# A gated short-convolution and retention encoder: two plain gate tiles a layer instead of four, and the splits of h's combinations in two groups

## The chip, the cores and the metric

The kernel runs on one core of one Trainium2 chip. The metric is the device time of one execution in microseconds (us), as the median of a few runs. Everything is computed in float32 accuracy.

## What is computed

The reference runs a small encoder step of two layers over 1088 rows: 1024 rows of new streams and 64 rows of running streams, each 1024 wide. Cut to what matters here:

```
h = rmsnorm(x, g)
p = h @ w_in            # 1024 -> 9216 columns: hc|B|C|zA|q|k|v|zR|gA|gR
a = ((b * conv3(c * hc)) * silu(z_a)) @ w_a
o = retention(rotary(q), rotary(k), v), head-normed, * silu(z_r)
r = o @ w_r
x = x + (sigmoid(g_a) * a + sigmoid(g_r) * r) @ w_o
```

The change is inside `p = h @ w_in`: in the way in which the 2048 columns of gA and gR are computed, and in the order of the preparation for it.

## The kernel before

**Layout.** h stands transposed on chip: 128 partitions are 128 input features, and the free axis holds the 1088 rows (COLS). A column tile of w_in is 128 output columns by 1024 inputs, handled as eight pieces of 128 inputs (k). To keep float32 accuracy every operand is split into a high part (rounded to the fp32r format that the matrix engine reads) and a low part (the rest), and a product is three matmuls: high by high, low by high, high by low. The engines are called PE (TensorE), DVE (VectorE), ACT (ScalarE) and POOL (GpSimd); SP (SyncE) issues the DMAs. Each runs its own program in order, and semaphores tie them together.

**Two ways to compute a column tile.** The first is plain: `gate_unit` (L1574) computes one tile of 128 columns with 8 k x 3 parts x 4 blocks of 272 rows = 96 matmuls (L1597). Its weights are loaded to w_raw and split by POOL in `split` (L664: L680 makes w_hi, L682 w_lo). Before the change the first NG = 4 tiles of a layer (gA 0, gR 0, gA 1, gR 1) go this way. DVE multiplies the result by the row norms rs in `gate_first` (L1148: L1158, L1159), ACT takes the sigmoid in its own `gate_first` (L807: L809), and SP stores it.

The second is a pair: two column tiles together form a 2 x 2 block problem (two halves of the inputs, two halves of the rows), solved with seven products in place of eight (Strassen's scheme in Winograd's form). `product` (L1602) is one of them: 4 k x 3 parts x 2 blocks of 272 rows = 24 matmuls (L1608), so a pair is 168. `pair` (L1613) runs them in the order M1, M2, M5, M6, M3, M7, M4. PAIRS lists the pairs of a layer: 34 before, the last six of them gate pairs (G, m = 2 to 7).

**What a pair's products read.** M1, M2 and M3 read the blocks B11, B21, B22 of h itself; M5, M6, M7 and M4 read T1, T2, T3 and T4, sums and differences of these blocks, made once a layer. For k = 0 to 3: SP loads two tiles of x (`load_xs`, L414) from DRAM, ACT scales one (`scale_xs`, L796: L800), DVE forms the combinations in the order T1, T3, T2, T4 (`combine_t`, L1127: L1134, L1135, L1137, L1139; the semaphore t_added counts them), ACT writes their high parts (`high_t`, L802: L805) and DVE their low parts (`low_t`, L1141: L1145; t_ready counts the k). The load of k = 2 waits for the combinations of k = 0, that of k = 3 for those of k = 1.

**What prepares the weights of a pair.** POOL forms sums of the weights and the low parts for M1, M2, M5, M6 (`prepare_first` L693, `prepare_second` L708: L691, L702, L705, L714, L717). ACT writes all seven high parts (`high_w` L811: L828), and DVE the low parts for M3, M7, M4 (`low_w` L1162: L1166). The high parts of a layer's first pair lie in memory that the gate units' weights use, so they wait for those units: M1's and M2's for the last but one, M5's and M6's for the last.

**What takes the products away.** ACT copies a region of PSUM out to snap (`take` L831: L838) behind M1, M5, M6 and M7, and DVE adds (L1178). M6 starts over in the region in which M1 and M2 lie, so PE waits for the copy of M1 ahead of M6. In the first pair of a layer that copy also waits for all 16 combinations, as snap shares memory with xs.

**Order at the head of a layer.** The orders are written out by hand. PE: NG gate units, then the pairs. DVE before: for each k combinations, low parts (four), then the scaling of gate k. ACT before: scale xs 0 and 1, copy rs (in layer 0 the copy comes first), then highs of k = 0, gate 0, highs of k = 1, scale xs 2, gate 1, highs of k = 2, scale xs 3, M1 and M2, highs of k = 3, gate 2, the other weight highs, gate 3, then the copies of pair 0. The first pair starts when the gates before the last are scaled and M1's weights are split; M2 waits for the last gate; M5 waits for t_ready of all four k. POOL: splits of the units, then the pairs. SP: xs 0, xs 1, pair 0, units 2 and 3, xs 2, gate 0's store, xs 3, gate 1's store, pair 1, the other stores.

Of the kernel before, what the change touches and what calls it, by code (L numbers as in the profile page):

```python
# [43 lines left out]

NG = 4
PAIRS = [(kind, m) for m in range(KT) for kind in "AB"] + [(kind, h) for h in range(HEADS) for kind in "VZK"] \
    + [("G", m) for m in range(NG // 2, KT)]
NP = len(PAIRS)  # L50
# [8 lines left out]
M1, M2, M5, M6, M3, M7, M4 = range(7)  # L59
B11, B21, T1_, T2_, B22, T3_, T4_ = range(7)  # L60
# [54 lines left out]
def build(nc, x_prompt, x_sample, state_conv, state_ret, norm_g, w_in, conv_w, w_a, w_r, w_o, final_g,  # L115
          rope_c, head_c, ident_c, y_prompt, y_sample, conv_p, ret_p, conv_s, ret_s, x_keep):
    with ExitStack() as ctx:
# [204 lines left out]
        xs_scaled, t_added, t_high, t_ready = sem("xs_scaled"), sem("t_added"), sem("t_high"), sem("t_ready")  # L322
# [431 lines left out]
        def _(act):  # L754
# [41 lines left out]
            def scale_xs(l, k):  # L796
                b = 1 - k % 2
                act.wait_ge(xs_loaded[b], 32 * (2 * l + k // 2 + 1))
                m = PG + l * KT + k
                do(xs[b][0][:, :], xs[b][0][:, :], ACT.Copy, scale=par[:, m:m + 1]).then_inc(xs_scaled, 1)  # L800

            def high_t(l, k):  # L802
                for i, order in ((T1_, 1), (T3_, 2), (T2_, 3), (T4_, 4)):
                    act.wait_ge(t_added, 16 * l + 4 * k + order)
                    do(t_hi[i][:, k, :], t_raw[i][:, k, :], ACT.Copy).then_inc(t_high, 1)  # L805

            def gate_first(l, i):  # L807
                act.wait_ge(g_scaled, 16 * l + i + 1)
                do(XB[i % 2], XB[i % 2], ACT.Sigmoid).then_inc(out_act, 1)  # L809

            def high_w(l, n, j):  # L811

                g = l * NP + n
                src = {M1: (0, 0), M2: (0, 1), M4: (1, 1)}.get(j)
                if n == 0:
                    if j < 4:
                        act.wait_ge(unit_done, l * NU + (U_G + NG - 1 if j < 2 else U_G + NG))
                    else:
                        act.wait_ge(t_added, 16 * l + 12)
                else:  # L820
                    act.wait_ge(product_done, 7 * (g - 1) + j + 1)
                if src is not None:
                    act.wait_ge(pair_loaded[n % 2], 32 * pair_count(l, n))
                    a = w_pair[n % 2][:, src[0], 4 * src[1]:4 * src[1] + 4, :]
                else:
                    act.wait_ge(s_added, 4 * g + {M5: 1, M6: 2, M3: 3, M7: 4}[j])
                    a = (sA if j in (M5, M3) else sB)[:, :, :]
                do(s_hi[j][:, :, :], a, ACT.Copy).then_inc(s_high, 1)  # L828
# [93 lines left out]
            for l in range(LAYERS):  # L922
                if l == 0:
                    for k in range(KT):
                        high_h(0, k, x[:, k, :])
                        if k in (1, 3):
                            square_rows(NCH - 1 + k // 2)
                else:
                    scale_xs(l, 0)
                copy_rstd(l)  # L930
                if l == 0:
                    scale_xs(l, 0)
                scale_xs(l, 1)
                high_t(l, 0)
                gate_first(l, 0)
                high_t(l, 1)
                scale_xs(l, 2)
                gate_first(l, 1)
                high_t(l, 2)
                scale_xs(l, 3)  # L940
                high_w(l, 0, M1)
                high_w(l, 0, M2)
                high_t(l, 3)
                for i in range(2, NG - 1):
                    gate_first(l, i)
                for j in (M5, M6, M3, M7, M4):
                    high_w(l, 0, j)
                for i in range(max(2, NG - 1), NG):
                    gate_first(l, i)
                for n in range(NP):  # L950
                    more = n + 1 < NP
                    if n and PAIRS[n - 1][0] != "A":
# [99 lines left out]
            l = LAYERS - 1  # L1052
# [28 lines left out]
        def _(dve):  # L1081
# [56 lines left out]
                dve.wait_ge(t_added, 16 * l + 4 * k + 3)  # L1138
                stt(t4, x21, gain, t2, ALU.mult, ALU.subtract).then_inc(t_added, 1)  # L1139

            def low_t(l, k):  # L1141
                dve.wait_ge(t_added, 16 * l + 4 * k + 4)
                for order, i in enumerate((T1_, T3_, T2_, T4_)):
                    dve.wait_ge(t_high, 16 * l + 4 * k + order + 1)
                    r = tt(t_lo[i][:, k, :], t_raw[i][:, k, :], t_hi[i][:, k, :].bitcast(F32), ALU.subtract)  # L1145
                r.then_inc(t_ready, 1)

            def gate_first(l, i):  # L1148

                j = i % 2  # L1150
                dve.wait_ge(unit_done, l * NU + U_G + i + 1)
                dve.wait_ge(rstd_copied, 2 * (l + 1))
                if i >= 2:
                    dve.wait_ge(g0_stored[j], 16 * (NG // 2 * l + i // 2))
                elif l:
                    dve.wait_ge(x_stored[KT - 2 + j], 16 * (l + 1))
                b0, b3 = G_BANKS[j][0], G_BANKS[j][3]
                tt(parts(XB[j][:, 0:3 * PART]), ps[:, b0:b0 + 3, 0:PART], parts(rs[:, 0:3 * PART]), ALU.mult)  # L1158
                i = tt(XB[j][:, 3 * PART:COLS], ps[:, b3, 0:PART], rs[:, 3 * PART:COLS], ALU.mult)  # L1159
                i.then_inc(g_scaled, 1)  # L1160
# [155 lines left out]
            for l in range(LAYERS):  # L1316
# [13 lines left out]
                for k in range(4):  # L1330
                    if k:
                        combine_t(l, k)
                    low_t(l, k)
                    gate_first(l, k)
                for j in (M3, M7, M4):
                    low_w(l, 0, j)
                for n in range(NP):
                    more = n + 1 < NP
# [104 lines left out]
                for m in range(KT):  # L1443
                    dve.wait_ge(unit_done, l * NU + U_R + m + 1)
                    dve.wait_ge(gr_loaded[m % 2], 16 * (l * (KT // 2) + m // 2 + 1))
                    for psum, cols in slot_pieces(m % 2):
                        i = tt(cols(XB[m % 2]), psum, cols(XB[m % 2]), ALU.mult)
# [36 lines left out]
            l = LAYERS - 1  # L1484
# [51 lines left out]
        def _(pe):  # L1536
# [76 lines left out]
            def pair(l, n):  # L1613
                g = l * NP + n
                if n == 0:
                    pe.wait_ge(g_scaled, 16 * l + NG - 1)
                if g:
                    pe.wait_ge(combined, 4 * g - 1)
                    pe.wait_ge(snapped, 4 * g)
                pe.wait_ge(s_low_pool, 4 * g + 1)  # L1620
                product(l, n, M1)
                if n == 0:
                    pe.wait_ge(g_scaled, 16 * l + NG)
                pe.wait_ge(s_low_pool, 4 * g + 2)
                product(l, n, M2)
                pe.wait_ge(s_low_pool, 4 * g + 3)
                pe.wait_ge(t_ready, 4 * (l + 1))
                product(l, n, M5)
                pe.wait_ge(s_low_pool, 4 * g + 4)
                pe.wait_ge(snapped, 4 * g + 1)  # L1630
                product(l, n, M6)
                pe.wait_ge(s_low_dve, 3 * g + 1)
                pe.wait_ge(snapped, 4 * g + 2)
                product(l, n, M3)
                pe.wait_ge(s_low_dve, 3 * g + 2)
                pe.wait_ge(snapped, 4 * g + 3)
                product(l, n, M7)
                pe.wait_ge(s_low_dve, 3 * g + 3)
                if g:
                    pe.wait_ge(combined, 4 * g)  # L1640
                product(l, n, M4)
# [326 lines left out]
```

## Time and profile before

| | |
|---|---|
| median of 3 runs | 2302.12 us (2302.1 to 2303.01) |
| the profiled execution | 2303.73 us |
| its span, first to last instruction | 2301.9 us |
| PE busy | 2280.5 us, 99% |
| DVE, ACT, POOL busy | 60%, 38%, 39% |
| DMA | 128 GB/s on average |

The profile is one execution, taken by the hardware profiler; times are microseconds from the span's start. A row of a timeline gives the start, the length, the engine, the line of the kernel, the operation, output<-input and a count (x4: four such operations merged). In brackets stands the idle time of the engine ahead of it, and what ended it. Operations of one engine overlap a little at their ends, so the distance between the starts of two neighbours is a few hundredths shorter than the length shown.

### The profile page before, as it was taken

To read this page: it belongs to the slowest core of one execution; us is meant where nothing else is said; L and a number is where in the kernel's file an instruction comes from. 1 tells how busy PE (TensorE), PEld (TensorE's weight loads), DVE (VectorE), ACT (ScalarE), POOL (GpSimd) and SP (SyncE) were. 2 spreads that over 40 slices of the span, in tenths; PEclk is the share of its full clock that TensorE was granted. 3 is DMA by queue.
4 is the path that set the end of the run, shared out by engine and by line. 5 is a ranking of instruction groups with operands and counts; after the bars stand their busy time and mean duration, and the time that the engine had idled before them with its cause. 6 is when DMAs were issued, how large, how long until landed. Compare 5 with 4: busy or idle time off the path is not lost.

```text
span 2301.9 us, 40644 instructions
## 1 busy us (share of the span) xinstructions
PE 2280.5 (99%) x17005; PEld 2259.7 (98%) x17005; DVE 1378.5 (60%) x1486; ACT 869.6 (38%) x1366; POOL 902.9 (39%) x603
## 2 busy tenths in 40 slices
PE   7999999999999999999999999999999999999998
PEld 7999999999999999999999999999999999999998
DVE  6776777556663565643476776774566526556334
ACT  6433333344444444322233333334334444333133
POOL 3555665566555300000046556554665551000000
PEclk9999999999999999999999999999999999999999
DMA  8222122234333565554452221223343326656444
GB/s 299 85 73 67 49 75 65 76 124 133 128 102 113 200 215 192 186 165 124 134 172 75 66 64 59 66 65 115 124 134 112 99 94 231 226 196 199 124 151 133
DMA packets 260519, 294.06 MB, mean 128 GB/s; under 512 B 9032, under 2 KB 218224, under 8 KB 260336
## 3 DMA queue, kind: packets, MB, share of 16 engines
q1 hardware_dynamic: 260176, 291.40, 39.1%
q8 instruction: 135, 2.21, 0.4%
q14 instruction: 48, 0.39, 0.1%
q10 hardware_dynamic: 160, 0.05, 0.0%
HBM read 206.84 MB, written 84.57 MB: 127 GB/s over the span
## 4 chain that ended last, share of the span: by engine, by line
PE 93%; issue 2%; DVE 1%; POOL 1%; ACT 1%; DMA 1%; SPq 0%; DVEq 0%; ACTq 0%; POOLq 0%
PE ps L1608 61%; PE ps L1650 21%; PE ps L1869 3%; PE ps L1597 2%; PE ps L1659 1%; PE ps L1658 1%; PE ps L1657 1%; PE ps L1699 1%; PE ps L1754 1%; PE ps L1688 1%; POOL s_lo L691 0%; SPq L517 0%; DVE t_lo L1145 0%; DMA xs<-x_keep 0%; PE ps L1670 0%
## 5 line engine op out<-in xcount | busy, mean ns | idle before, releaser
L1608 PE MATMUL ps<-t_hi,s_lo 128*128 128x272 f32 x3808 | 788.1, 288 | 0.0
L1608 PE MATMUL ps<-t_hi,s_hi 128*128 128x272 f32 x3808 | 787.4, 288 | 0.5 <-ACT snap L838 0.5
L1608 PE MATMUL ps<-t_lo,s_hi 128*128 128x272 f32 x3808 | 785.0, 288 | 0.0
L1608 PEld LDWEIGHTS ps<-t_hi,s_hi 128*128 128x128 f32 x3808 | 598.7, 188 | 0.9 <-issue 0.9
L1608 PEld LDWEIGHTS ps<-t_lo,s_hi 128*128 128x128 f32 x3808 | 598.5, 189 | 0.0
L1608 PEld LDWEIGHTS ps<-t_hi,s_lo 128*128 128x128 f32 x3808 | 594.4, 189 | 0.0
L1178 DVE TENSOR_TENSOR e<-ps,snap 128x544 f32<-128x544 f32 x272 | 196.0, 723 | 518.1 <-PE ps L1608 390.8
L691 POOL TENSOR_TENSOR s_lo<-w_pair,s_hi 128x512 fp32r<-128x512 f32 x136 | 230.2, 1692 | 322.9 <-ACT s_hi L828 322.9
L838 ACT ACTIVATE snap<-ps 128x544 f32<-128x544 f32 x272 | 169.1, 622 | 433.3 <-PE ps L1608 432.9
L828 ACT ACTIVATE s_hi<-w_pair 128x512 fp32r<-128x512 f32 x204 | 127.5, 628 | 168.9 <-PE ps L1608 167.2
L702 POOL TENSOR_TENSOR sA<-w_pair 128x512 f32<-128x512 f32 x68 | 89.2, 1311 | 219.9 <-DVE s_lo L1166 219.9
L725 POOL TENSOR_TENSOR power<-means,neg_half 128x4 f32<-128x4 f32 (+1 forms) x24 | 22.5, 939 | 325.9 <-DVE means L1274 325.9
L828 ACT ACTIVATE s_hi<-sA 128x512 fp32r<-128x512 f32 x136 | 85.4, 628 | 139.2 <-PE ps L1608 74.5
L882 ACT ACTIVATE w_hi<-w_raw 128x1024 fp32r<-128x1024 f32 x52 | 55.1, 1060 | 201.4 <-PE ps L1650 65.4
L680 POOL TENSOR_TENSOR w_hi<-w_raw,zero 128x1024 fp32r<-128x1024 f32 x12 | 22.9, 1909 | 258.9 <-PE ps L1650 178.6
L705 POOL TENSOR_TENSOR sB<-sA,w_pair 128x512 f32<-128x512 f32 x68 | 113.7, 1672 | 0.0
L714 POOL TENSOR_TENSOR sA<-w_pair,sB 128x512 f32<-128x512 f32 x68 | 109.0, 1603 | 5.3
L691 POOL TENSOR_TENSOR s_lo<-sA,s_hi 128x512 fp32r<-128x512 f32 x68 | 96.2, 1415 | 36.5 <-ACT s_hi L828 36.5
L1182 DVE SCALAR_TENSOR_TENSOR X<-U,par,X 128x1024 f32<-128x1024 f32 x64 | 95.5, 1531 | 13.8 <-ACT X L856 13.3
L691 POOL TENSOR_TENSOR s_lo<-sB,s_hi 128x512 fp32r<-128x512 f32 x68 | 96.3, 1417 | 8.1 <-ACT s_hi L828 8.0
L717 POOL TENSOR_TENSOR sB<-w_pair 128x512 f32<-128x512 f32 x68 | 94.4, 1389 | 5.3
L1650 PE MATMUL ps<-prod_hi,w_hi 128*128 128x384 f32 (+1 forms) x384 | 88.9, 339 | 0.0
(242 smaller groups left out, 3715.8 us busy)
## 6 DMA issues: line engine op xcount, KB each, us to landing
w_pair<-in_w_in_dram SPq DMA_DIRECT2D x136, 512.0 KB, 5.1
w_raw<-in_w_o_dram SPq DMA_DIRECT2D x24, 512.0 KB, 5.2
xs<-x_keep SPq DMA_DIRECT2D x16, 544.0 KB, 6.3
prod_keep<-e SPq DMA_DIRECT2D x16, 544.0 KB, 2.7
v_keep<-e SPq DMA_DIRECT2D x16, 544.0 KB, 6.9
z_keep<-e SPq DMA_DIRECT2D x16, 544.0 KB, 3.7
prod_raw<-prod_keep SPq DMA_DIRECT2D x16, 544.0 KB, 6.3
vT<-v_keep SPq DMA_DIRECT2D x16, 544.0 KB, 7.5
```

The source lines that it names most:

```text
L691: tt(s_lo[j][:, :, :], src, s_hi[j][:, :, :].bitcast(F32), ALU.subtract).then_inc(s_low_pool, 1)
L702: tt(sA[:, :, :], quadrant(l, n, 1, 0), quadrant(l, n, 1, 1), ALU.add).then_inc(s_added, 1)
L705: tt(sB[:, :, :], sA[:, :, :], quadrant(l, n, 0, 0), ALU.subtract).then_inc(s_added, 1)
L714: tt(sA[:, :, :], quadrant(l, n, 0, 1), sB[:, :, :], ALU.subtract).then_inc(s_added, 1)
L717: tt(sB[:, :, :], quadrant(l, n, 0, 0), quadrant(l, n, 1, 0), ALU.subtract).then_inc(s_added, 1)
L828: do(s_hi[j][:, :, :], a, ACT.Copy).then_inc(s_high, 1)
L838: do(parts(snap[i][:, :]), region((0, 4, 0, 0)[i]), ACT.Copy).then_inc(snapped, 1)
L1178: tt(parts(out), psum, kept_part, ALU.add).then_inc(combined, 1)
L1182: i = stt(X1[:, out:out + n], U[:, u - back:u - back + n], par[:, w:w + 1], X1[:, out:out + n], ALU.mult, ALU.add)
L1608: i = mm(ps[:, r + p, 0:PART], s[j][:, k, :], b[operand][:, k, p * PART:(p + 1) * PART], start=(FRESH[j] and k == 0 and t == 0), stop=(k = ...
L1650: i = mm(ps[:, 3 * slot_ + c, 0:cn], w[u % 2][:, k * P:(k + 1) * P], b[:, c * THIRD:c * THIRD + cn], start=(k == 0 and t == 0), stop=(k == ...
L1869: j = mm(ps[:, b, 0:n], w[u % 2][:, k * P:(k + 1) * P], src[:, a:a + n], start=(k == 0 and t == 0), stop=(k == KT - 1 and t == 2))
```

## The change

NG becomes 2: the tiles gA 1 and gR 1 are no longer plain gate units; they become one more pair (G, 1), in front of the other G pairs, so that a layer has 35 pairs. The high and low splits of T1 to T4 are done in two groups, by the product that reads them: T1 and T2 ("early", for M5 and M6) for all four k, then T3 and T4 ("late", for M7 and M4). Between the early ones ACT makes the high parts of the first weights (M1, M2, M5, M6), and both ACT and DVE put M3's among the late ones. M5 now waits for the early group alone, M7 for the late one. On DVE the scaling of gate 0 stands ahead of the early lows of k = 0, that of gate 1 ahead of those of k = 2. In layer 0 the scaling of xs 0 on ACT moves ahead of the copy of rs.

```diff
--- before.py
+++ after.py
@@ -44,7 +44,7 @@
 
 
 
-NG = 4
+NG = 2
 PAIRS = [(kind, m) for m in range(KT) for kind in "AB"] + [(kind, h) for h in range(HEADS) for kind in "VZK"] \
     + [("G", m) for m in range(NG // 2, KT)]
 NP = len(PAIRS)
@@ -799,8 +799,8 @@
                 m = PG + l * KT + k
                 do(xs[b][0][:, :], xs[b][0][:, :], ACT.Copy, scale=par[:, m:m + 1]).then_inc(xs_scaled, 1)
 
-            def high_t(l, k):
-                for i, order in ((T1_, 1), (T3_, 2), (T2_, 3), (T4_, 4)):
+            def high_t(l, k, early):
+                for i, order in ((T1_, 1), (T2_, 3)) if early else ((T3_, 2), (T4_, 4)):
                     act.wait_ge(t_added, 16 * l + 4 * k + order)
                     do(t_hi[i][:, k, :], t_raw[i][:, k, :], ACT.Copy).then_inc(t_high, 1)
 
@@ -925,28 +925,27 @@
                         high_h(0, k, x[:, k, :])
                         if k in (1, 3):
                             square_rows(NCH - 1 + k // 2)
-                else:
-                    scale_xs(l, 0)
+                scale_xs(l, 0)
                 copy_rstd(l)
-                if l == 0:
-                    scale_xs(l, 0)
                 scale_xs(l, 1)
-                high_t(l, 0)
+                high_t(l, 0, True)
                 gate_first(l, 0)
-                high_t(l, 1)
+                high_w(l, 0, M1)
+                high_t(l, 1, True)
                 scale_xs(l, 2)
+                high_w(l, 0, M2)
+                high_t(l, 2, True)
+                scale_xs(l, 3)
                 gate_first(l, 1)
-                high_t(l, 2)
-                scale_xs(l, 3)
-                high_w(l, 0, M1)
-                high_w(l, 0, M2)
-                high_t(l, 3)
-                for i in range(2, NG - 1):
-                    gate_first(l, i)
-                for j in (M5, M6, M3, M7, M4):
+                high_w(l, 0, M5)
+                high_t(l, 3, True)
+                high_w(l, 0, M6)
+                for k in range(4):
+                    high_t(l, k, False)
+                    if k == 0:
+                        high_w(l, 0, M3)
+                for j in (M7, M4):
                     high_w(l, 0, j)
-                for i in range(max(2, NG - 1), NG):
-                    gate_first(l, i)
                 for n in range(NP):
                     more = n + 1 < NP
                     if n and PAIRS[n - 1][0] != "A":
@@ -1138,10 +1137,10 @@
                 dve.wait_ge(t_added, 16 * l + 4 * k + 3)
                 stt(t4, x21, gain, t2, ALU.mult, ALU.subtract).then_inc(t_added, 1)
 
-            def low_t(l, k):
+            def low_t(l, k, early):
                 dve.wait_ge(t_added, 16 * l + 4 * k + 4)
-                for order, i in enumerate((T1_, T3_, T2_, T4_)):
-                    dve.wait_ge(t_high, 16 * l + 4 * k + order + 1)
+                for order, i in enumerate((T1_, T2_) if early else (T3_, T4_)):
+                    dve.wait_ge(t_high, 16 * l + (0 if early else 8) + 2 * k + order + 1)
                     r = tt(t_lo[i][:, k, :], t_raw[i][:, k, :], t_hi[i][:, k, :].bitcast(F32), ALU.subtract)
                 r.then_inc(t_ready, 1)
 
@@ -1330,9 +1329,14 @@
                 for k in range(4):
                     if k:
                         combine_t(l, k)
-                    low_t(l, k)
-                    gate_first(l, k)
-                for j in (M3, M7, M4):
+                    if k % 2 == 0:
+                        gate_first(l, k // 2)
+                    low_t(l, k, True)
+                for k in range(4):
+                    low_t(l, k, False)
+                    if k == 1:
+                        low_w(l, 0, M3)
+                for j in (M7, M4):
                     low_w(l, 0, j)
                 for n in range(NP):
                     more = n + 1 < NP
@@ -1624,7 +1628,7 @@
                 pe.wait_ge(s_low_pool, 4 * g + 2)
                 product(l, n, M2)
                 pe.wait_ge(s_low_pool, 4 * g + 3)
-                pe.wait_ge(t_ready, 4 * (l + 1))
+                pe.wait_ge(t_ready, 8 * l + 4)
                 product(l, n, M5)
                 pe.wait_ge(s_low_pool, 4 * g + 4)
                 pe.wait_ge(snapped, 4 * g + 1)
@@ -1634,6 +1638,7 @@
                 product(l, n, M3)
                 pe.wait_ge(s_low_dve, 3 * g + 2)
                 pe.wait_ge(snapped, 4 * g + 3)
+                pe.wait_ge(t_ready, 8 * (l + 1))
                 product(l, n, M7)
                 pe.wait_ge(s_low_dve, 3 * g + 3)
                 if g:
```

By its parameters the odd number of pairs also changes, without an edit, which of the two weight buffers a layer's last pair uses.

## Rows read from the trace of the kernel before

**Rows 1.** Busy shares of the whole span, the page's first part

```profile
PE 2280.5 (99%) x17005; PEld 2259.7 (98%) x17005; DVE 1378.5 (60%) x1486; ACT 869.6 (38%) x1366; POOL 902.9 (39%) x603
```

**Rows 2.** Chain that ended last, in order of time: start, length, what

```profile
85.70 706.81 PE ps L1608 x5640
```

**Rows 3.** Timeline of PE, head of layer 0: start, length, engine, line, operation

```profile
40.02 0.39 PE L1597 MATMUL ps<-t_hi,w_hi 128*128 128x272 f32 x1 [0.36 <-POOL w_lo L682]
...
52.19 0.42 PE L1597 MATMUL ps<-t_hi,w_hi 128*128 128x272 f32 x2
...
76.29 0.42 PE L1608 MATMUL ps<-t_hi,s_hi 128*128 128x272 f32 x2
```

**Rows 4.** Busy time by stretch: PE, PEld, DVE, ACT, POOL, clock, DMA

```profile
40.02:76.17 36.15, 36.15 (x288) 36.15 (x288) 35.65 (x38) 17.44 (x24) 15.55 (x8) 1.00 0.59 176
```

**Rows 5.** Timeline of DVE, head of layer 0

```profile
39.01 1.54 DVE L1134 TENSOR_TENSOR t_raw<-xs 128x544 f32<-128x544 f32 x1 [3.54 <-ACT xs L800]
...
45.35 1.00 DVE L1158 TENSOR_TENSOR U<-ps,rs 128x816 f32<-128x816 f32 x1
...
46.62 1.75 DVE L1134 TENSOR_TENSOR t_raw<-xs 128x544 f32<-128x544 f32 x1
...
52.76 7.50 DVE L1145 TENSOR_TENSOR t_lo<-t_raw,t_hi 128x544 fp32r<-128x544 f32 x4
60.18 1.00 DVE L1158 TENSOR_TENSOR X<-ps,rs 128x816 f32<-128x816 f32 x1
...
61.45 0.71 DVE L1134 TENSOR_TENSOR t_raw<-xs 128x544 f32<-128x544 f32 x1
...
64.41 2.63 DVE L1145 TENSOR_TENSOR t_lo<-t_raw,t_hi 128x544 fp32r<-128x544 f32 x4
66.95 1.00 DVE L1158 TENSOR_TENSOR U<-ps,rs 128x816 f32<-128x816 f32 x1
...
68.22 1.81 DVE L1134 TENSOR_TENSOR t_raw<-xs 128x544 f32<-128x544 f32 x1
```

**Rows 6.** Timeline of POOL, head of layer 0

```profile
45.89 1.89 POOL L680 TENSOR_TENSOR w_hi<-w_raw,zero 128x1024 fp32r<-128x1024 f32 x1 [5.92 <-DMA w_raw<-in_w_in_dram]
...
57.27 1.77 POOL L702 TENSOR_TENSOR sA<-w_pair 128x512 f32<-128x512 f32 x1
...
68.16 1.29 POOL L705 TENSOR_TENSOR sB<-sA,w_pair 128x512 f32<-128x512 f32 x1
```

**Rows 7.** Timeline of ACT, head of layer 0

```profile
41.60 2.29 ACT L805 ACTIVATE t_hi<-t_raw 128x544 fp32r<-128x544 f32 x4
...
66.06 1.13 ACT L828 ACTIVATE s_hi<-w_pair 128x512 fp32r<-128x512 f32 x2
...
84.96 0.60 ACT L838 ACTIVATE snap<-ps 128x544 f32<-128x544 f32 x1
```

**Rows 8.** Timeline of PE where the first pair's M6 begins

```profile
85.70 0.49 PE L1608 MATMUL ps<-t_hi,s_hi 128*128 128x272 f32 x2 [0.25 <-ACT snap L838]
```

**Rows 9.** DMA issues of windows from 30.4, 33.9 and 1165.0; us to landing

```profile
xs<-x_keep SPq DMA_DIRECT2D x2, 544.0 KB, 6.5
...
w_pair<-in_w_in_dram SPq DMA_DIRECT2D x2, 512.0 KB, 9.5
...
w_pair<-in_w_in_dram SPq DMA_DIRECT2D x1, 512.0 KB, 7.7
```

**Rows 10.** PE alone by stretch: busy, granted clock, DMA share, GB/s

```profile
20.00:22.90 2.90, 0.11 (x2) 0.64 0.40 162
22.90:27.00 4.10, 4.09 (x18) 0.50 1.01 402
28.00:30.00 2.00, 2.00 (x18) 1.00 1.01 391
```

**Rows 11.** Timeline of DVE and of PE, head of layer 1

```profile
1165.88 0.79 DVE L1139 SCALAR_TENSOR_TENSOR t_raw<-xs,par,t_raw 128x544 f32<-128x544 f32 x1
...
1182.20 0.42 PE L1597 MATMUL ps<-t_hi,w_hi 128*128 128x272 f32 x2
```

## The prediction

> **What bounds the kernel now.** I read the page's busy shares first: the reader is to see that the matrix engine (PE) works 99% of the span [rows 1]. The chain that ended last confirms it: from the first pair's fourth product to the end of the pairs the chain is PE alone, 5640 matmuls of line 1608 in 706.81 us [rows 2]. So a change pays only by taking matmuls away, and costs wherever it makes PE wait. One pair is 7 products of 24 matmuls, 168 x 706.81/5640 = 21.05 us; one product is 3.01 us. The timeline of PE at the head of layer 0 shows the gate units: unit 1 starts at 40.02, unit 2 at 52.19, the first pair at 76.29, so two units are 24.10 us, one is 12.05 [rows 3].
>
> The second thing to see is who covers whom in that head. In the 36.15 us of units 1 to 3 VectorE (DVE) is busy 35.65 us [rows 4]: it forms and splits the combinations T1 to T4 of h there. Product M5 of the first pair needs them, and they are ready only just behind unit 3. **The units that the change removes are the cover of work that nearly fills it.**
>
> **What is taken away and added.** Per layer two gate units go (24.10 us) and one pair comes (21.05 us), since that gate tile is now computed by the seven products: -3.05 us, -6.1 us over two layers, if nothing waits. The new pair's elementwise work (two multiplications by rs, two sigmoids, two stores on SP's queue) runs beside later products as in the six G pairs a layer that are there; were that cover gone, DVE's part alone would be 2 x 1.27 us, the price of a gate multiplication [rows 5]. Odd NP turns the parities of the buffers over, so that the first A weights may load one pair earlier: worth nothing, since PE waits for no load there in the chain [rows 2].
>
> **DVE's chain to the early half, layer 0.** Its order is now: combination k = 0, gate 0, early lows of 0 (T1, T2), combination 1, its lows, combination 2, gate 1, its lows, combination 3, its lows. Durations undisturbed by others: a combination of four operations 64.41 - 61.45 = 2.96; four lows 66.95 - 64.41 = 2.54, so 0.635 each; a gate 68.22 - 66.95 = 1.27 [rows 5]. That is 4 x 2.96 + 8 x 0.635 + 2 x 1.27 = 19.5 us. It starts at 39.01 as now, and its first operation is held behind POOL's w_lo as now (1.54 instead of 0.71, 0.8 more) [rows 5]: 59.3 if nothing else held it.
>
> **POOL holds DVE.** Between 46.62 and 60.18 DVE did 2.96 + 2.54 us of such work in 13.56 us, while POOL ran its two splits and the first sum of the pair's weights (five operations, 45.89 to 59.04) [rows 5, 6]. Later one operation took 1.81 instead of 0.71 beside one 512-column operation of POOL [rows 5, 6]: 1.10 us lost. The gate multiplication at 45.35, which reads PSUM, took its usual 1.00 beside a POOL operation [rows 5]. The change takes both splits away, but moves the first pair's preparation into this stretch: sum, low M1, sum, low M2, low M5, sum, low M6 stand ahead of the last early lows, seven operations. POOL can begin once the pair's weights have landed, about 9.5 us behind their issue near 34 [rows 9], thus near 44, and each low follows a high that ScalarE (ACT) now makes between its T pieces. Bounds: 0 (all fall into gaps or beside gates) and 7 x 1.10 = 7.7 us. I take 7.2 (one half beside a gate), as DVE has hardly a gap: the early half is ready at **66.4**. On this the Trainium skill has a rule, "SBUF — State Buffer", section "SBUF: two separate sides": a DVE operation with two SBUF inputs and a GpSimd operation that reads SBUF exclude each other for a whole instruction, and the later one waits it out. By that, with 1.29 for each [rows 6] instead of 1.10, the sum below would be some 2.7 us larger in all, near 2317.6; I keep the measured loss.
>
> **What PE does.** The first pair starts at 52.2. M2 waits for gate 1's scaling, which stands behind combination 2 on DVE (about 57.2 instead of 55.2), and M5, unhindered at 58.2, waits for the early half until 66.4. M6 overwrites the region that ACT copies out for M1, and that copy (take) is queued on ACT behind everything of the head; PE already waits 0.25 us for it today [rows 8]. ACT can only go on once combination 3 has made T2, 0.8 (its fourth operation [rows 11]) + 1.27 (two lows) + 1.10 = 3.2 us ahead of 66.4, at 63.2. Then: T2's high 0.57, M6's high 0.56, eight late highs at 0.57, three more weight highs at 0.56, the copy 0.60 [rows 7], 8.0 us: 71.2. Third, the clock. Early in the kernel PE had next to no work from 20.0 to 22.9; the granted clock fell, stood at 0.50 (1.2 GHz) from 22.9 to 27 when matmuls ran again, and was 1.00 (2.4 GHz) from 28 [rows 10]. I expect the same in a wait of eight us: about 4.7 us at half rate, in which 2.35 us of work is done, so M5 ends at 66.4 + 4.7 + 0.66 = 71.8 and M6 starts there. Cost of the clock beyond the copy: 0.6 us (between 0, clock stays up, and 4, both M5 and M6 at half rate). M3 to M4 wait for nothing more: the late lows need 8 x 0.635 + 0.6 us and about 1.5 for POOL, ready by 73.6, and M7 starts near 78. M6 unhindered would start at 61.2: 10.6 us late, of which 0.25 exists now, 10.35. Layer 0: -3.05 + 10.35 = **+7.3**.
>
> **Layer 1.** Combination 0 is made ahead (its last operation at 1165.88) [rows 11], and DVE then stands until unit 0 is done, at 1182.20 - 12.05 = 1170.15 [rows 11]. From 1170.4: 3 x 2.96 + 8 x 0.635 + 2 x 1.27 = 16.5, and all seven POOL operations, 7.7, as the pair, issued at 1164.9, lands 7.7 later [rows 9]: ready 1194.6. M5 at half rate ends at 1200.0; the copy, by the same sum, is there at 1199.4. M6 unhindered 1182.2 + 9.0 = 1191.2: 8.8 late, less 0.25. Layer 1: -3.05 + 8.5 = **+5.5**.
>
> **Small edits.** In layer 0 ACT scales the first xs tile ahead of copying rs. xs was issued at 31.0 and landed 6.5 later [rows 9], 37.5; then 1.2 and 1.2 us make rs ready at 39.9, just ahead of unit 1's 40.0. Cost 0, at most 1 us if the load lands later. SP issues two loads less between the pair's and the next xs (which waits for combination 0 anyway). The second group of highs and the wait of M7 cost what is summed above.
>
> **Sum.** +7.3 + 5.5 = +12.8. The profiled execution took 2303.73 us (span 2301.9), 1.6 above the median of the runs, 2302.12. It would become 2316.5; the median **2314.9**.
>
> **The rivals.** (a) *POOL does not hold DVE to speak of*, since its operations fall into gaps. Then DVE's gate 1 decides: unit 1 ends at 52.3, and behind it gate 1, lows 2, combination 3, lows 3 take 6.8, 59.1; ACT's queue then gives M6 at 59.1 - 2.1 + 8.0 = 65.0, 3.8 late. Per layer -3.05 + 3.55 = +0.5: **2303.1**, no change. Against it: the 13.56 us stretch. (b) *The early half is in time*, and the whole gain is kept: **2296.0**, faster. The place is the second combination of k = 3; ACT's queue of 8.0 us behind it meets M6's 61.2 only if it is done by 53.2, but unit 1, whose gate stands before it on DVE, ends at 52.3. Only a take ahead of the late highs would allow it, and it is queued behind them. (c) *Half the collisions*: M5 and M6 some 3.6 us earlier in each layer, **2307.7**. (d) *The clock stays low through M5 and M6*: M5 6.0 long, M6 3.0 longer, 3.6 more a layer, **2322**. (e) That the change does not do what it says: the diff shows PE's loop over NG units, so the units do go.
>
> **Chances.** Forecast 0.67; (a) 0.07; (b) 0.04; (c) 0.13; (d) 0.09. Range 2305.5 to 2320: below it takes in (c), above it a loss of 1.27 for each POOL operation and half of the low clock's 7. About 0.2% (4.6 us) is what a measurement of this kernel can tell from no change. Slower by more: the forecast, (d) and most of (c), whose price is near that bound, 0.86; within: (a) and the rest of (c), 0.10; faster: (b), 0.04.
>
> **What would show it.** In the timeline of PE a gap ahead of the first pair's M5 of about 8 us altogether (M2's included) in layer 0 and 6 in layer 1, released by DVE's t_lo; a second, for ACT's snap, gone or under 1 us where M5 ran at half rate; in the windows a granted clock of 0.5 behind the gap. DVE operations of 1.8 to 2 us in the head beside POOL's. 192 matmuls of line 1597 fewer and 168 of line 1608 more a layer. Wrong would be the forecast if t_lo's early half ended before 60 us, or if the copy for M1 released M6 without a wait.

## The result, and the profile after

The changed kernel took 2317.68 us (median of 6 runs, 2316.62 to 2317.97), the kernel before, on the same chip, 2303.20 (6 runs, 2302.10 to 2305.05): a ratio of 1.0062, 95% interval 1.0049 to 1.0075. The change makes the kernel slower by 14.5 us. The profiled execution took 2317.73 us (span 2315.9). The forecast was +12.8 us and 2314.9, slower, range 2305.5 to 2320.

PE is as busy as in [rows 1]:

```profile
PE 2281.4 (99%) x16957; PEld 2259.8 (98%) x16957; DVE 1387.3 (60%) x1496; ACT 881.3 (38%) x1388; POOL 907.3 (39%) x611
```

The waits of PE in the changed kernel (total us, times, longest us). Before, the pairs had one kind, 0.5 us in all for snap:

```profile
PE ps L1612 <- DVE t_lo L1144: 9.4, 2, 5.4
...
PE ps L1612 <- DVE X L1158: 2.7, 2, 2.5
...
PE ps L1612 <- DVE e L1177: 1.2, 1, 1.2
...
PE ps L1612 <- ACT snap L838: 0.9, 2, 0.4
```

Where they stand: the timeline of PE, layer 0, from gate unit 1 (39.57) and the first pair (51.62) on. M2 starts at 57.24, M5 at 65.96, M6 at 71.54, and the second pair's M3 at 96.55:

```profile
39.57 0.42 PE L1601 MATMUL ps<-t_hi,w_hi 128*128 128x272 f32 x2
...
51.62 0.42 PE L1612 MATMUL ps<-t_hi,s_hi 128*128 128x272 f32 x2
...
57.24 0.52 PE L1612 MATMUL ps<-t_hi,s_hi 128*128 128x272 f32 x2 [2.46 <-DVE X L1158]
65.96 0.79 PE L1612 MATMUL ps<-t_hi,s_hi 128*128 128x272 f32 x2 [3.92 <-DVE t_lo L1144]
...
71.54 0.63 PE L1612 MATMUL ps<-t_hi,s_hi 128*128 128x272 f32 x2
...
96.55 0.49 PE L1612 MATMUL ps<-t_hi,s_hi 128*128 128x272 f32 x2 [0.44 <-ACT snap L838]
```

And layer 1, M1 at 1190.07, M5, M6 at 1206.64 (M2 waited 0.24), then the second pair's M1 and M3:

```profile
1190.07 0.42 PE L1612 MATMUL ps<-t_hi,s_hi 128*128 128x272 f32 x2
...
1202.20 0.79 PE L1612 MATMUL ps<-t_hi,s_hi 128*128 128x272 f32 x2 [5.44 <-DVE t_lo L1144]
...
1206.64 0.41 PE L1612 MATMUL ps<-t_hi,s_hi 128*128 128x272 f32 x2
...
1220.03 0.52 PE L1612 MATMUL ps<-t_hi,s_hi 128*128 128x272 f32 x2 [1.21 <-DVE e L1177]
1232.74 0.49 PE L1612 MATMUL ps<-t_hi,s_hi 128*128 128x272 f32 x2 [0.42 <-ACT snap L838]
```

In layer 0 M6 unhindered would start at 51.62 + 9.03 = 60.65. It is 10.89 late; with 0.44 at the second pair and less the 0.25 of [rows 8] that is 11.1, and with -3.05 for the units and the pair +8.0. In layer 1 M6 is 1206.64 - 1199.10 = 7.54 late; with 1.21 and 0.42 behind it, -0.25 and -3.05: +5.9. Together +13.9, and the two spans differ by 2315.9 - 2301.9 = 14.0. What these terms leave out is small and cancels: unit 1 began 0.45 us earlier than before (39.57 against 40.02), and the stretch behind M6 came out about half a microsecond longer in each layer, in layer 0 in part because M6's first matmuls still ran below the full clock (0.63 us for the row at 71.54).

The granted clock, in windows of PE (us; busy and matmuls; clock; DMA share; GB/s), to be read beside [rows 10]:

```profile
58.40:61.90 3.50, 3.50 (x17) 0.52 0.78 222
...
62.00:65.00 3.00, 0.04 (x1) 1.00 1.01 265
...
65.00:65.50 0.50, 0.00 (x0) 0.70 0.00 0
...
66.00:71.50 5.50, 5.50 (x24) 0.50 0.01 3
...
1201.50:1202.00 0.50, 0.00 (x0) 0.84 0.00 0
...
1202.20:1207.70 5.50, 5.50 (x33) 0.72 0.02 4
```

In layer 0 the clock fell twice. It went to 0.50 at about 58.4, 1.1 us after M2 had begun behind its wait of 2.46 us, so M2 ended at half rate. From 62.0 to 65.0, while PE stood, it was 1.00 again. At about 65.2, still in the 3.92 us in front of M5, it fell a second time, and M5 ran at half rate from its first matmul to its last. In layer 1 the clock fell once, near the end of the 5.44 us, and was back at about 1205.2: M5 took 4.44 us instead of 5.58.

DVE's and POOL's timelines of layer 0, to be read beside [rows 5] and [rows 6]: DVE's operations of 1.8 us stand where POOL has one. Six low parts took 6.06 us where 3.8 are their own.

```profile
52.59 1.82 DVE L1134 SCALAR_TENSOR_TENSOR t_raw<-xs,par,xs 128x544 f32<-128x544 f32 x1
...
60.74 1.79 DVE L1136 SCALAR_TENSOR_TENSOR t_raw<-xs,par,t_raw 128x544 f32<-128x544 f32 x1
...
63.38 6.06 DVE L1144 TENSOR_TENSOR t_lo<-t_raw,t_hi 128x544 fp32r<-128x544 f32 x6
```

```profile
52.21 1.62 POOL L691 TENSOR_TENSOR s_lo<-w_pair,s_hi 128x512 fp32r<-128x512 f32 x1 [3.67 <-ACT s_hi L828]
58.94 1.30 POOL L691 TENSOR_TENSOR s_lo<-sA,s_hi 128x512 fp32r<-128x512 f32 x1 [5.11 <-ACT s_hi L828]
...
63.82 1.42 POOL L691 TENSOR_TENSOR s_lo<-sB,s_hi 128x512 fp32r<-128x512 f32 x1 [1.87 <-ACT s_hi L828]
```

### The profile page after: what moved, and what is told of

Its sections match the earlier page's. It is cut to its first block and busy times, and to the rows that moved or that the text cites. A ratio compares the mean times of both kernels' runs of the same rounds, so it can differ in the third digit from the quotient of the medians.

```text
span 2315.9 us, 40640 instructions
## 1 busy us (share of the span) xinstructions
PE 2281.4 (99%) x16957; PEld 2259.8 (98%) x16957; DVE 1387.3 (60%) x1496; ACT 881.3 (38%) x1388; POOL 907.3 (39%) x611
## 5 line engine op out<-in xcount | busy, mean ns | idle before, releaser
L1612 PE MATMUL ps<-t_hi,s_hi 128*128 128x272 f32 x3920 | 813.5, 289 | 14.1 <-DVE t_lo L1144 9.4
L1612 PE MATMUL ps<-t_hi,s_lo 128*128 128x272 f32 x3920 | 813.4, 289 | 0.0
L1612 PE MATMUL ps<-t_lo,s_hi 128*128 128x272 f32 x3920 | 810.3, 288 | 0.0
L1612 PEld LDWEIGHTS ps<-t_hi,s_hi 128*128 128x128 f32 x3920 | 618.6, 189 | 15.6 <-POOL s_lo L691 9.7
L1612 PEld LDWEIGHTS ps<-t_lo,s_hi 128*128 128x128 f32 x3920 | 618.2, 189 | 0.0
L1612 PEld LDWEIGHTS ps<-t_hi,s_lo 128*128 128x128 f32 x3920 | 614.0, 189 | 0.0
L1177 DVE TENSOR_TENSOR e<-ps,snap 128x544 f32<-128x544 f32 x280 | 201.7, 723 | 528.0 <-PE ps L1612 401.5
L705 POOL TENSOR_TENSOR sB<-sA,w_pair 128x512 f32<-128x512 f32 x70 | 118.8, 1697 | 0.0
L680 POOL TENSOR_TENSOR w_hi<-w_raw,zero 128x1024 fp32r<-128x1024 f32 x8 | 15.2, 1895 | 239.6 <-PE ps L1655 178.6
L691 POOL TENSOR_TENSOR s_lo<-sB,s_hi 128x512 fp32r<-128x512 f32 x70 | 99.1, 1416 | 12.8 <-ACT s_hi L828 12.8
L828 ACT ACTIVATE s_hi<-sB 128x512 fp32r<-128x512 f32 x140 | 87.3, 623 | 12.7 <-POOL sB L717 10.0
```

The source lines that it names most:

```text
L691: tt(s_lo[j][:, :, :], src, s_hi[j][:, :, :].bitcast(F32), ALU.subtract).then_inc(s_low_pool, 1)
L705: tt(sB[:, :, :], sA[:, :, :], quadrant(l, n, 0, 0), ALU.subtract).then_inc(s_added, 1)
L1177: tt(parts(out), psum, kept_part, ALU.add).then_inc(combined, 1)
L1612: i = mm(ps[:, r + p, 0:PART], s[j][:, k, :], b[operand][:, k, p * PART:(p + 1) * PART], start=(FRESH[j] and k == 0 and t == 0), stop=(k = ...
```

## The experiments

Theory A: the two gate units were cover; without them the first pair waits for DVE's splits, which POOL's preparation of the weights holds up, and behind DVE stand ACT's copy and the low clock. Rivals: the new order of the splits, not the missing units, makes the loss (B); POOL doesn't matter (C); the clock alone makes the loss (D).

**count_only**: the kernel before with two gate tiles, its order kept.

```
-NG = 4
+NG = 2
-                    gate_first(l, k)
+                    if k < NG:
+                        gate_first(l, k)
```

> Two gate units a layer, with the old order and one group of splits. My theory (DVE's serial chain ahead of M5 sets the head; the regrouping shortens it): all eight more lows and the pair's weights stand ahead of M5, so M1 starts some 9 us late in layer 0 and M5 near 71 instead of 66, and the loss of each layer grows by 5 to 6 us over the changed kernel: about 2329 us. Rival (the regrouped order itself is what costs, and the count alone keeps its 6 us): 2297 to 2303 us.

Measured: 2326.64 us, ratio 1.0101 (1.0086 to 1.0116), near the theory's 2329. M1 started 9.0 us late, as expected, and M5 at 70.06. The waits:

```profile
PE ps L1609 <- POOL s_lo L691: 17.1, 2, 9.0
...
PE ps L1609 <- ACT snap L838: 5.2, 2, 2.6
```

**order_only**: the changed kernel's order of the splits with four gate tiles (NG = 4, gates 2 and 3 put back among the late splits and behind them). One part of the new order can't be had with four units: the first weights' high parts lie in the units' memory, so ACT makes them behind all of T's.

> Four gate units as before, with the splits in two groups. My theory: the four units cover the whole preparation, PE waits nowhere in the head but for the first pair's M6, and the time is that of the kernel before within 1 us, 2302 to 2304 us. Rival (the regrouping costs by itself, through the later weights on ACT and DVE): 2306 us or more, with a wait of PE ahead of M1 or M5.

Measured: 2302.10 us, ratio 0.9997 (0.9988 to 1.0007); in the pairs PE waits 0.5 us for snap, as before. So B falls for the two groups of splits; the early place of the weights' highs, which this run doesn't have, stands in the changed kernel only. But the count alone costs 23.6 us (against 2303.01) and both together 14.5, so the new order as a whole saves 9 us of what the missing cover costs: M1's high part no longer stands on ACT behind the splits of three k.

**small_pool**: the changed kernel with POOL's operations on the first pair of a layer cut from 512 to 128 columns. The rest of these columns is left out. M5, M6, M3 and M7 of this pair take their weights' high parts (M3 and M7 the low parts too) straight from one quadrant, and M1, M2, M5 and M6 read one slice of low parts four times, so this pair's values are other ones, at the same number of matmuls.

```
-                tt(s_lo[j][:, :, :], src, s_hi[j][:, :, :].bitcast(F32), ALU.subtract).then_inc(s_low_pool, 1)
+                c = 1 if n == 0 else 4
+                tt(s_lo[j][:, 0:c, :], src[:, 0:c, :], s_hi[j][:, 0:c, :].bitcast(F32), ALU.subtract).then_inc(s_low_pool, 1)
```

> The changed kernel with POOL's eight operations for the first pair of a layer cut to 128 of 512 columns; the low parts and sums of that pair are then incomplete, and what M1 to M4 read in their place is other data of the same size, so only the first pair's values differ. Theory of exclusion (each of seven POOL operations holds DVE about 1.1 us): the DVE operations of 1.8 us in the head shrink to 0.7 to 1.1, M5 starts near 60 in layer 0 instead of 66, and then M6 waits for ACT's copy (snap) until about 65; some 5 us less in layer 0 and 4 in layer 1, about 2308 us. Rival (POOL does not hold DVE; the long operations are waits for ACT or for memory): no change, 2317 us. Rival (the chain is only DVE's, ACT's queue binds nothing): M6 follows M5 at once, near 2301 us.

Measured: 2306.02 us, ratio 1.0014 (1.0004 to 1.0023), 11.7 us less than the changed kernel. Its timelines of PE and of DVE, layer 0:

```profile
60.76 0.49 PE L1615 MATMUL ps<-t_hi,s_hi 128*128 128x272 f32 x2 [2.27 <-DVE t_lo L1147]
65.86 0.49 PE L1615 MATMUL ps<-t_hi,s_hi 128*128 128x272 f32 x2 [1.85 <-ACT snap L841]
```

```profile
57.06 0.99 DVE L1139 SCALAR_TENSOR_TENSOR t_raw<-xs,par,t_raw 128x544 f32<-128x544 f32 x1
...
58.99 4.42 DVE L1147 TENSOR_TENSOR t_lo<-t_raw,t_hi 128x544 fp32r<-128x544 f32 x6
```

M5 comes 5.2 us earlier (5.8 counted from gate unit 1, which began later here, at 40.17), no DVE operation in this stretch is near 1.8 us, and the wait for ACT's copy now shows. C falls: POOL's seven operations ahead of the early half are most of M5's delay, and the copy stands 1.9 us behind it.

**kept_busy**: the changed kernel, with matmuls of no use, on t_hi into a bank that M4 starts afresh, put ahead of M2 (16 in layer 0, 2 in layer 1) and of M5 (38 and 40), so that PE works through most of its waits.

> The changed kernel with matmuls of no use put ahead of M2 (16 in layer 0, 2 in layer 1) and ahead of M5 (38 and 40), written to a bank that M4 starts afresh, so that PE is not idle where it waits. Granted clock 1.00 through the head. My theory: M5 then takes 3.0 us instead of 5.6 and 4.4, but ACT's copy for M1, which is ready at 70.2 in layer 0 and 1206.4 in layer 1, takes over ahead of M6, so only 1.4 and 0.2 us come back: about 2316 us. Rival (the low clock is a cost of its own): 2.6 and 1.5 us come back, 2313.5 us. Rival (clock without effect): 2317.7 us.

Measured: 2317.60 us, ratio 1.0064 (1.0049 to 1.0079). PE's timeline and a window over M5:

```profile
66.03 0.52 PE L1612 MATMUL ps<-t_hi,s_hi 128*128 128x272 f32 x2 [0.55 <-DVE t_lo L1144]
70.47 0.49 PE L1612 MATMUL ps<-t_hi,s_hi 128*128 128x272 f32 x2 [1.17 <-ACT snap L838]
...
83.96 0.52 PE L1612 MATMUL ps<-t_hi,s_hi 128*128 128x272 f32 x2 [1.22 <-DVE e L1177]
```

```profile
66.00:70.00 4.00, 3.27 (x24) 1.00 0.00 0
```

The clock stayed at 1.00, M5 took 3.3 us instead of 5.6, and nothing came of it, not even the 1.6 us of the text above: M6 waited 1.17 for the copy and the second pair 1.22 for a combination, a bound that the text didn't have. D falls. Behind DVE's early half two more bounds stand within 2 us of each other.

**by_slice**: the changed kernel, where PE waits for T1's and T3's slices one by one inside M5 and M7.

```
                 for k in range(4):
+                    if n == 0 and j in (M5, M7):
+                        pe.wait_ge(t_ready, 8 * l + (4 if j == M7 else 0) + k + 1)
```

> The changed kernel, but the tensor engine's wait for the early low parts stands ahead of each quarter of M5 (slice k waits for slice k) instead of ahead of all of M5, and so with the late ones and M7. Theory of stacked bounds (three waits lie within 1 to 2 us of each other): M5's first three quarters run ahead of 65.96, M5 ends near 67 in layer 0, but M6 then waits for ACT's first copy of region 0 into snap (it was ready near 70.2 to 70.5 with kept_busy), and pair 1's first product waits for DVE's combination e. So only 1 us or less is gained in layer 0 and about as little in layer 1: 2316 to 2317.5. Rival (the early low parts are the only bound of the head): M5 ends some 4.5 us earlier in layer 0 and 2.5 us earlier in layer 1 and everything behind follows: about 2311.

Measured: 2318.66 us, ratio 1.0069 (1.0056 to 1.0083). M5's last slice waited until 65.82 and M6 until 70.28, for the copy:

```profile
65.82 0.82 PE L1614 MATMUL ps<-t_hi,s_hi 128*128 128x272 f32 x2 [3.07 <-DVE t_lo L1144]
70.28 0.79 PE L1614 MATMUL ps<-t_hi,s_hi 128*128 128x272 f32 x2 [2.73 <-ACT snap L838]
```

That DVE is the only bound falls. The expected gain of up to 1 us didn't come either, and the trace shows why: M6 began 1.26 us earlier than in the changed kernel, but now the low clock lay in M6. A window over it:

```profile
70.30:75.80 5.50, 5.50 (x24) 0.50 0.11 28
```

M3 followed at 75.85, in the changed kernel at 74.78, so the early start was lost again and 1.1 us more. In layer 1 M6 ran at half rate in the same way, from 1206.87 to 1212.44.

**fine**: can the loss be won back by order? Two gate tiles; ACT, DVE and POOL go through the head by lists, PE waits by slice in all of the first pair's products that use T. In the lists c12 makes T2 of slice 1, h a high and l a low part of T (T1, slice 0: h10), w a weight's part, g a gate, s an xs scaling, t a snap copy, e a combination of products, w1: a part of the second pair's weights:

```
DVE  c01 c03 c02 c04 l10 c11 c13 l20 c12 g0 c14 l11 c21 c23 c22 l12 g1 c24 l21 c31 c33 c32 l13 l22
     c34 e0 l23 w3 l30 l40 w7 l31 l41 l32 l33 w4 l42 l43 e1 e2 w1:3 e3 w1:7 w1:4
ACT  s0 rs h10 s1 h20 h11 w1 w2 g0 s2 h40 h41 h12 h21 w5 s3 h13 h30 h22 w6 h31 h23 t0 h42 h32 t1
     g1 w3 w7 t2 w4 h43 h33 w1:1 w1:2 t3 w1:5 w1:6 w1:3 w1:7 w1:4
POOL loM1 sA loM2 sB loM5 loM6 sA' sB'
```

> Two gate tiles a layer, as in the changed kernel, but ACT, DVE and POOL go through the head in an order written by hand, with the splits put by product and slice: low parts of T1 first, T2 and T3 behind them, gate 1's scaling behind T1's third slice, the first two snap copies among the high parts, pair 1's first weights prepared ahead of DVE's last low parts; the tensor engine waits for each quarter of M5, M6, M7 and M4. A schedule worked out from the durations of the rows (POOL's operations holding DVE's as in the trace of the changed kernel) leaves the tensor engine 1.4 us of waits in layer 0 (ahead of M3) and 0.6 us in layer 1. Theory (the loss of the changed kernel is the order and the grain of the head, not the amount of work in it): the two gate units' 3.05 us a layer come back less these waits: 2303.0 - 6.1 + 2.0 = 2299, range 2297 to 2303. Rival (the three engines' work in the head can't be fitted under one gate unit and five products, whatever the order): 2305 or more, with waits for t_lo of over 3 us.

Measured: 2317.47 us, ratio 1.0066 (1.0052 to 1.0080). PE and SP's queue, layer 0:

```profile
65.49 0.52 PE L1654 MATMUL ps<-t_hi,s_hi 128*128 128x272 f32 x2 [0.66 <-DVE s_lo L1205]
...
94.16 0.79 PE L1654 MATMUL ps<-t_hi,s_hi 128*128 128x272 f32 x2 [6.80 <-ACT snap L878]
```

```profile
64.36 7.16 SPq L420 DMA_DIRECT2D w_pair<-in_w_in_dram  x4
```

In the first pair PE waits 0.67 and 0.66 us in layer 0 and nowhere over 0.2 in layer 1, near the 1.4 and 0.6 worked out, and the rival falls: the helpers' work does fit under one gate unit and the products. But the whole time didn't follow, for 6.8 us stand in each layer at the second pair's M3 (the texts below call it "pair 2's M5"; it is M3 of the second pair). Its copy is queued on ACT behind the first pair's convolution, which waits for DVE.

**fine_load**: fine, with `load_pair(l, 1)` ahead of `store_gate(l, 1)` on SP.

> fine with one more edit: SP issues the load of pair 1's weights ahead of gate 1's store, not behind it. In fine the tensor engine waited only 0.67 and 0.66 us in layer 0's head, but ACT scaled gate 1 at 62.9, SP's store and the load behind it went out at 64.0 and 64.4, the weights landed at 71.1 and 6.8 us of wait stood at pair 2's M5 in each layer. Theory (the head is then free of waits and only the late load is left): pair 1's weights land before 60, POOL prepares them from about 65 on, the two waits of 6.8 us go, and with the two gate units' 6.1 us the time is 2299, range 2297 to 2302. Rival (ACT and DVE are behind at pair 1 for their own work, the load is only what shows): 1 to 4 us of wait at pair 1 or 2 stay in each layer, 2303 or more.

Measured: 2315.50 us, ratio 1.0053 (1.0039 to 1.0067):

```profile
72.44 0.52 PE L1654 MATMUL ps<-t_hi,s_hi 128*128 128x272 f32 x2 [1.19 <-DVE t_lo L1185]
74.16 0.80 PE L1654 MATMUL ps<-t_hi,s_hi 128*128 128x272 f32 x2 [0.70 <-DVE t_lo L1185]
...
94.73 0.79 PE L1654 MATMUL ps<-t_hi,s_hi 128*128 128x272 f32 x2 [2.79 <-ACT snap L878]
```

The theory falls: only 2 us were gained. The second pair's sA came at 68.45 instead of 71.07, and now ran beside the low parts of T3 and T4, which PE had to wait for. At the second pair's M3 2.79 and 3.36 us were left, which is what the rival said.

**fine_g** and **fine_load_g**: the two kernels with a gate pair as the first of a layer.

```
+PAIRS = [("G", 1)] + [(kind, m) for m in range(KT) for kind in "AB"] \
+    + [(kind, h) for h in range(HEADS) for kind in "VZK"] + [("G", m) for m in range(2, KT)]
```

> fine with one more edit: the first pair of a layer is a gate pair (GA, GR tile 1, with the buffers E2, E3), and the 16 A and B pairs come one place later. In fine and fine_load the tensor engine's longest wait (6.8 and 6.8 us, and 2.8 and 3.4 us) stands at pair 2's M5: ACT's copy into snap is queued behind the convolution's first tap of pair 0, which waits for DVE, and DVE came to the convolution 9 us after pair 1's start where before it came 2 us after it. Theory (with two gate units less at the head the backlog of ACT, DVE and POOL lasts into pairs 1 and 2, and only a pair whose finish is light gives it time to be worked off): the waits at pair 2's M5 go with what they cost in clock, and 2301 to 2305 is left. Rival (the backlog only moves on to the next pairs, since A and B pairs leave the helpers no slack): 2310 or more, with a wait at pair 3 or 4.

> The same edit on fine_load, where pair 1's weights land early and POOL's first operations on them run beside DVE's low parts of T3 and T4 (waits of 1.19, 0.70 and up to 0.67 us at M7 and M4 in each layer). Theory as for fine_g: the waits at M7 and M4 stay, those at pair 2's M5 go: 2302 to 2305, near fine_g; rival: 2310 or more.

Measured: 2315.68 us, ratio 1.0056 (1.0043 to 1.0068), and 2310.20 us, ratio 1.0033 (1.0021 to 1.0045). In fine_g:

```profile
89.47 0.79 PE L1654 MATMUL ps<-t_hi,s_hi 128*128 128x272 f32 x2 [5.71 <-ACT snap L878]
```

Neither text was right for fine_g: the wait didn't go and didn't move to later pairs, it moved to the second pair's M6, whose copy (88.72) stood on ACT behind the gate pair's sigmoids (86.50), which waited 3.11 for DVE. In fine_load_g that wait is 0.81 and 1.73; it was the copy's place in ACT's queue.

**fine_last**: fine_load_g with the orders mended by these rows. ACT: "w3 g1 w7 t2 w4 h33 h43 w1:1 w1:2 t3 w1:5 w1:6 t4 w1:3 w1:7 w1:4", t4 being the second pair's first copy; DVE: "w3 l30 l31 l32 w7 l40 l33 w4 l41 l42 l43 e1 e2 e3 f0 w1:3 w1:7 w1:4", f0 the gate pair's scaling; and POOL waits for T3's last low part before the second pair.

> fine_load_g with the order of the helpers mended where its rows and those of fine_g show a wait: ACT copies region 0 of pair 1 into snap ahead of M3's, M7's and M4's highs of the next pair (that copy ended the waits of 5.7 and 6.0 us in fine_g, 0.8 and 1.7 in fine_load_g), ACT takes sA' for M3 ahead of gate 1, DVE finishes the gate pair while it would wait, takes T3's low parts before T4's, and POOL begins on pair 1's weights only when T3's low parts are there (so that they don't hold each other as in fine_load_g: t_lo 3.8 us in all). Theory: the tensor engine waits under 2 us a layer in the head, what is left is 2302 less the gate units' 6 us and back the waits of 2 to 3: 2299, range 2297 to 2303. Rival (a third of the helpers' work has to stand somewhere, another wait of 1 to 3 us takes the place of each one that goes): 2304 to 2309.

Measured: 2301.58 us (11 runs; before 2302.89, 15 runs), ratio 0.9996 (0.9987 to 1.0005). Its waits:

```profile
PE ps L1660 <- ACT snap L879: 1.5, 4, 0.4
PE ps L1660 <- DVE e L1221: 1.5, 1, 1.5
PE ps L1660 <- DVE s_lo L1209: 1.2, 2, 0.7
...
PE ps L1660 <- DVE X L1202: 0.4, 1, 0.4
```

Their sum is 4.6 us, the longest 1.53 us, and the mean clock is 0.997 as before. The sum closes: two gate units less per layer -6.1, + 4.6 - 0.5 = -2.0, where the spans of the profiled executions differ by 2.1 (2299.8 against 2301.9) and the medians by 1.3. The 14.5 us are won back, and most of what the two units fewer should bring is eaten by waits of 0.3 to 1.5 us.

**fine_best**: four of these waits taken up by swaps in the lists (g1 ahead of l12, sA' ahead of loM6, w3 right behind t0, the second pair's second copy ahead of w1:7) and the heads' pairs in the order Z, K, V.

> fine_last with its remaining waits of the tensor engine (5.0 us in all, of which 0.45 for gate 1, 0.65 and 0.53 for M3's low part, 1.5 for combinations of region 0 and 2 into snap, 1.5 for a combination at 1816) taken up one by one: DVE scales gate 1 ahead of T1's third low part, POOL makes sA' ahead of M6's low part, ACT takes sA' for M3 right behind the first snap copy and pair 1's second snap copy ahead of M7's highs, and the heads' pairs go Z, K, V, so that no gate pair follows a pair that stores the same two buffers. Theory: some 3 to 4 us of these 5 go: 2298, range 2296 to 2300.5, the first version that is faster than the kernel before by more than 0.1%. Rival (they only move): 2301 to 2303.

Measured: 2302.40 us, ratio 1.0001 (0.9992 to 1.0010):

```profile
PE ps L1661 <- POOL s_lo L699: 1.8, 4, 0.8
...
PE ps L1661 <- DVE t_lo L1190: 0.5, 1, 0.5
```

The rival was right in the main: the waits for X, for M3's low part and for the combination at 1816 are gone, and M5 and M6 wait instead; 3.9 us are left of 4.6. No version was found that is measurably faster than the kernel before.

## Why the prediction was right

**The cover.** Right: order_only and count_only show that the missing units and not the regrouping make the loss. The -3.05 us a layer hold too, since with them and the waits only 0.1 us of the span is left over, net.

**DVE's chain to the early half.** Right to half a microsecond. Forecast 39.01 to 66.4, measured 38.30 to 65.96, where M5 starts. Layer 1: the first pair starts 1190.07 - 1182.20 = 7.87 later than the forecast's frame, so its 1194.6 is 1202.5, and M5 started at 1202.20.

**POOL holds DVE.** Right, seven operations and 1.02 to 1.10 us each (1.82, 1.81 and 1.79 in place of 0.71 to 0.77), 7.4 us in all where 7.2 was taken; none fell beside a gate. small_pool took 5.2 us off M5 by this. One reading was weak: the gate multiplication at 45.35 began ahead of POOL's operation at 45.89, so it can't show that DVE's work on PSUM isn't held. The one at 66.95, behind POOL's start at 66.76, took 1.00 too and shows it. The Trainium skill's rule ("SBUF — State Buffer", section "SBUF: two separate sides") agrees in kind. That its figure, by the prediction's sum, gives 2317.6, near the median, doesn't speak for it: no operation lost 1.29, and the 2 us between 2314.9 and the median have other places, below.

**M2 and gate 1.** Forecast 57.2, measured 57.24. The gaps ahead of M5 are 6.4 us in layer 0, M2's included, where about 8 was forecast, since M2 at half rate filled a part; 5.7 in layer 1, where 6 was.

**M6, the copy and the clock.** The start is right (71.8 forecast, 71.54 measured), its make-up only in part. The copy was there at 70.18 (69.58 and 0.60), 1 us ahead of the 71.2 worked out: ACT had begun on T2's high at 62.56, not 63.2. The clock made M5 5.6 us long in layer 0, near the forecast (4.7 at half rate and 0.66), and it fell in the wait that it was ascribed to, at about 65.2. What the forecast didn't have is the fall inside M2 before that. It cost nothing: M2 was over by 62.1, and M5 couldn't start before 65.96. In layer 1 it came back sooner: M6 at 1206.64, where 1200.0 + 7.87 = 1207.9 was forecast. And kept_busy shows that the clock's share can't be had back here, since the next two bounds stand right behind it, while by_slice shows that it can still be added, in M6.

**"M3 to M4 wait for nothing more"** was true, and the forecast stopped one pair too early. The head's backlog went on into the second pair: POOL could begin on its weights only behind DVE's low part for M7, ACT's high, DVE's low and DVE's combination followed, and PE waited 1.21 for that. Layer 1's timelines of POOL and of DVE, where ACT's high, at 1217.64, lies between the rows:

```profile
1209.57 1.61 POOL L702 TENSOR_TENSOR sA<-w_pair 128x512 f32<-128x512 f32 x1 [6.38 <-DVE s_lo L1165]
...
1218.30 1.04 DVE L1165 TENSOR_TENSOR s_lo<-sA,s_hi 128x512 fp32r<-128x512 f32 x1 [4.73 <-ACT s_hi L828]
1219.27 0.71 DVE L1177 TENSOR_TENSOR e<-ps,snap 128x544 f32<-128x544 f32 x1
```

With 0.44 and 0.42 for the copies at M3 these are 2.1 us that the sum didn't have: the term that was left out. M6 came 1.0 us less late than forecast, both layers together (10.89 + 7.54 against 10.6 + 8.8), so 12.8 + 2.1 - 1.0 = 13.9, where the spans differ by 14.0 and the medians by 14.5. The two misses have opposite signs and about half cancel; that the total came within 2 us of the median is in this part luck.

**The rivals.** (a) and (c) fell with the collisions, (b) with M5's place. (d) fell: the low clock ended at 72.0, half a microsecond into M6. (e) fell: the products' matmuls are 3 x 3920 in place of 3 x 3808, 168 a layer more.

## What to carry to other kernels

Work that looks removable because it isn't the bound may be the cover of the engines beside it: before a matmul stage of 24 us is cut, lay the busy time of each helper in that stretch beside what is left. When the cover goes, several waits stand one behind another within 1 or 2 us, so that lifting one (clock, grain of a wait, an earlier load) brings little or nothing; here it took a new order on three queues, an earlier load and a light first pair together to come back to where the kernel had been. Follow the backlog at least one stage further than the first that waits.

## What was not expected of the hardware

A GpSimd and a VectorE operation on SBUF hold each other up in both directions. In fine_load, behind the head, the same scaling of E that took 1.28 us in the kernel before (at 99.29) took 2.38, and POOL's 1.29 took 2.33:

```profile
84.70 2.38 DVE L1229 TENSOR_TENSOR e<-e,rs 128x1088 f32<-128x1088 f32 x1
...
85.90 2.33 POOL L699 TENSOR_TENSOR s_lo<-w_pair,s_hi 128x512 fp32r<-128x512 f32 x1
```

And in fine_last one POOL addition that began beside a row of DVE's low parts took 3.59 us. The loss goes with the size of POOL's operation: beside 128 columns DVE's 0.78 became 0.99, beside 512 it became 1.8.

The granted clock fell at no fixed point of a wait. Twice it fell about 1.1 us after PE had begun again: in the changed kernel M2's rows of two matmuls, behind a wait of 2.46 us, are 0.42 us long up to 58.10 and 0.66 from 58.77, and in small_pool those of M6, behind a wait of 1.85 us from 65.86 on, are 0.66 from 67.25, while M5 there, behind 2.27 us, ran at a clock of 1.00 to its end. Twice it fell while PE still stood, ahead of M5: about 0.8 us before the end of the 3.92 us in layer 0, and 0.4 us before the end of the 5.44 us in layer 1. And it came back sooner behind the longer wait: M5 ran at half rate throughout in layer 0 (3.92 us of wait) and only in part in layer 1 (5.44 us). Why is open; no run here varied a wait by itself.
